# RWKV norm, GLA and merge of four branches in one stage

## The edit

One function, `gla_and_merge`, replaces `rwkv_finish`, `gla_prepare`, `turn_to_tokens`, `gla_scores`, `gla_scan`, `gla_finish` and `merge_branches`. The 32 merge tiles run by branch: Fourier (0) and convolution (3) first, then RWKV (1) and GLA (2). Each tile is cut into two halves of five matmul steps, and in TensorE's order steps of the RWKV norm and of GLA stand between the halves: the norm's and the gates' matmuls behind halves 0 to 3, one round of scores behind each of the halves 6 to 21, the turn at 22, the scan at 23 to 27, GLA's norm at 28. The first 16 tiles use one PSUM buffer (four banks) and GLA the other four banks; from tile 16 on the tiles alternate between two buffers. The scores use one PSUM buffer where they had two. The sums over branches are kept in `merged`; GpSimd adds to it. The activations and the first two weight tiles are loaded during the RWKV scan. `vpad` goes: the scan's matmuls write 64 rows of PSUM each. Loops of the merge are unrolled.

```diff
+    TILES = [(n, i) for n in (0, 3, 1, 2) for i in range(KD)]
+    NF, DENSE = len(TILES), 16
+    ROUND_AT, TURN_AT, SCAN_AT, NORM_AT = 6, 22, 23, 28
+    buf = lambda f: 0 if f < DENSE else f % 2
...
+            @block.tensor
+            def _(pe):
+                def half_tile(f, h):
+                    n, i = TILES[f]
+                    b = buf(f)
+                    free = f if f <= DENSE else f - 1
+                    if h == 0:
+                        if f >= 2:
+                            pe.wait_ge(w_in[f % 2], 16 * (f // 2))
+                        pe.wait_ge(gated, free)
+                        if f == DENSE + 1:
+                            pe.wait_ge(o_ready, 2)
+                    for k in range(5 * h, 5 * h + 5):
+                        if k == KD:
+                            pe.wait_ge(multiplied, free)
+                            if n == 1:
+                                pe.wait_ge(b_ready, 1)
+                            if n == 2:
+                                pe.wait_ge(c_ready, 1)
+                        for lo, hi in ((0, 512), (512, T)):
...
+                def score_round(n):
+                    pe.wait_ge(ql_ok, n + 1)
+                    if n == 0:
+                        pe.wait_ge(v_out, 3)
+                    if n >= 1:
+                        pe.wait_ge(copied, n)
+                    if n >= 2:
+                        pe.wait_ge(kl_ok, n - 1)
...
+                for j in range(2 * NF):
+                    half_tile(j // 2, j % 2)
+                    if j == 0:
+                        pe.wait_ge(y_ready, 1)
+                        head_sum(pe, m, wide, y).then_inc(y_mm, 1)
...
+                    if ROUND_AT <= j < ROUND_AT + NR:
+                        score_round(j - ROUND_AT)
...
+                    if SCAN_AT <= j < SCAN_AT + NT:
+                        for d in range(2):
+                            scan_step(j - SCAN_AT, d)
...
+            @block.scalar
...
+                sigmoid(0)
+                act.wait_ge(y_ready, 3)
+                act.activation(y2, y2, ACT.Sqrt).then_inc(y_rms, 1)
...
+                for j in range(ROUND_AT, 2 * NF):
+                    n, f = j - ROUND_AT, j // 2
+                    if 2 <= n and n + BUF < NR:
+                        decays(n + BUF)
+                    if j % 2:
+                        sigmoid(f)
...
+            @block.vector
...
+                for j in range(ROUND_AT, 2 * NF):
+                    n, f = j - ROUND_AT, j // 2
                     if n + 2 < NR:
                         query(n + 2)
-                    if 2 + BUF <= n + BUF < NR:
+                    if 2 <= n and n + BUF < NR:
                         start(n + BUF)
-                    copy(n)
+                    if j % 2:
+                        multiply(f)
+                    if n < NR:
+                        copy(n)
+                    if SCAN_AT <= j < SCAN_AT + NT - 1:
+                        for d in range(2):
+                            state(j - SCAN_AT, d)
...
@@ rwkv_scan
+                sp.dma_start(m.hT_back[:], m.hT_dram).then_inc(merge_in, 16)
+                for i in range(2):
+                    sp.dma_start(m.merge_ring[:, i, :], m.w_merge[i * NB]).then_inc(merge_in, 16)
```

More of the change, by code:

```diff
@@ L648, in _ @@
                             head_sum(pe, m, z, bonus).then_inc(bon_mm, 1)
[L651 to L672, removed]
 def rwkv_scan(nc, m, r):
@@ L1092, in _ @@
                                 grow_state(n, d)
[L1095 to L1133, removed]
 def rwkv(nc, m):
@@ L1174, in gla_prepare @@
[L1174 to L1241, removed]
-                    dve.wait_ge(exps, d + 1)
-                    dve.tensor_mul(r.qd[d][:], r.q[:], e1[:])
-                    dve.tensor_mul(r.kd[d][:], m.proj[:, GK, :], e2[:]).then_inc(prods, 1)
@@ L1259, in gla_scores @@
     asks = lambda ap, n: ap.rearrange("p (n two w) -> p n two w", two=2, w=width(n))[:, :, rounds[n][1], :]
-    with Tools(nc, "gla_scores") as a:
-        ring = lambda n: [a.sb(f"{n}_{b}", [P, T]) for b in range(BUF)]
-        diff, kl = ring("diff"), ring("kl")
-        ql = [a.sb(f"ql_{b}", [P, NT, H, HP]) for b in range(BUF)]
-        ps = a.ps("ps_gsc", [P, 2, 4, 512])
-        zeroed, from_mid, decay, ql_ok, kl_ok, sc_mm, copied, act_chain = a.sems(
-            "gzeroed", "from_mid", "gdecay", "ql_ok", "kl_ok", "gsc_mm", "gcopied", "gs_act")
-        with nc.Block() as block:
+    tiles = lambda ap: ap.rearrange("p (t i) -> p t i", i=P)
@@ new lines, in gla_and_merge, with _, tile @@
+    buf = lambda f: 0 if f < DENSE else f % 2
+    with Tools(nc, "gla_and_merge") as a:
+        two = lambda n, shape: [a.sb(f"{n}{d}", shape) for d in range(2)]
+        w, hT, pr = m.merge_ring, m.hT_back, m.proj
+        gate, part = a.sb("merge_gate", [P, 2, T]), a.sb("merge_part", [P, 2, T])
+        q, up = a.sb("g_q", [P, T]), a.sb("gla_up", [P, P])
+        cum, qd, kd = two("g_cum", [P, T]), two("g_qd", [P, T]), a.sb("g_kd", [P, 2, T])
+        end = two("g_end", [P, NT])
+        kdtok = a.sb("g_kdtok", [P, 2, NT, P])
+        sc = two("g_sc", [P, NT, H, P])
+        S0 = a.sb("gS0", [P, 2, BW])
+        late = a.sb("g_late", [P, BUF * NT * H * HP])
+        ql = [late[:, b * NT * H * HP:(b + 1) * NT * H * HP].rearrange("p (t h i) -> p t h i", t=NT, h=H)
+              for b in range(BUF)]
+        o = [late[:, d * 2 * T:(d + 1) * 2 * T].rearrange("p (c t) -> p c t", c=2) for d in range(2)]
+        S = [late[:, 4 * T + d * BW:4 * T + (d + 1) * BW] for d in range(2)]
+        Sfin = [kd[:, 0, d * BW:(d + 1) * BW] for d in range(2)]
+        inc = [kd[:, 1, d * BW:(d + 1) * BW] for d in range(2)]
+        vtok = flat(pr[:, U_:U_ + 2, :]).rearrange("p (t n) -> p t n", t=NT)
+        diff, kl = [pr[:, SB_ + b, :] for b in range(BUF)], [pr[:, SB_ + BUF + b, :] for b in range(BUF)]
+        x, l = [pr[:, SB_ + d, :] for d in range(2)], [pr[:, SB_ + 2 + d, :] for d in range(2)]
+        b, tail = pr[:, SB_ + 4, :], pr[:, SB_ + 5, :]
+        e1, e2, keep = pr[:, V_, :], pr[:, V_ + 1, :], pr[:, WA, :]
+        o2, sg = pr[:, SB_:SB_ + 2, :], pr[:, SB_ + 2:SB_ + 4, :]
+        y, y2 = m.branch[:, 2:4, :], m.branch[:, 4:6, :]
+        ps = a.ps("ps_merge", [P, 8, 512])
+        logit = lambda b: ps[:, 4 * b:4 * b + 2, :].rearrange("p k n -> p (k n)")
+        drive = lambda b: ps[:, 4 * b + 2:4 * b + 4, :].rearrange("p k n -> p (k n)")
+        work = ps[:, 4:8, :].rearrange("p k n -> p (k n)")
+        wide = ps[:, 4:8, :].rearrange("p (c k) n -> p c (k n)", c=2)
+        ps_o = [ps[:, 4 + d, 0:2 * P].rearrange("p (c t) -> p c t", c=2) for d in range(2)]
+        ps_S = [ps[:, 6 + d, 0:BW] for d in range(2)]
+        w_in, ahead = a.ring("wm_in", 2), a.sem("out_ahead")
+        done, gated, multiplied, added = a.sems("wm_done", "wm_gated", "wm_multiplied", "wm_added")
+        y_ready, y_mm, y_rms, b_ready = a.sems("y_ready", "y_sum", "y_rms", "b_ready")
+        (up_in, keep_set, up_mm, x_out, soft, cum_ok, exps, prods, v_mm, v_out, kd_mm, kd_out) = a.sems(
+            "gw_in", "gkeep_set", "gup_mm", "gx_out", "gsoft", "gcum", "gexps", "gprods", "gv_mm", "gv_out", "gkd_mm",
+            "gkd_out")
+        zeroed, from_mid, decay, ql_ok, kl_ok, sc_mm, copied = a.sems(
+            "gzeroed", "from_mid", "gdecay", "ql_ok", "kl_ok", "gsc_mm", "gcopied")
+        o_mm, S_mm, S_set, o_out, ctx_ok = (a.ring(n, 2) for n in ("go_mm", "gS_mm", "gS_set", "go_out", "gctx"))
+        states_in, states_out, o_ready, o_sum, o_rms, o_gate, c_ready, act_chain, dve_chain = a.sems(
+            "gstates_in", "gstates_out", "go_ready", "go_sum", "go_rms", "go_gate", "c_ready", "act_chain", "dve_chain")
+        with nc.Block() as block:
+            @block.sync
+            def _(sp):
+                for d in range(2):
+                    lo = GA + 32 * d
+                    sp.dma_start(up[lo:lo + 16, :], m.gla_a_up[0, d]).then_inc(up_in, 16)
+                def tile(f):
+                    n, i = TILES[f]
+                    sp.wait_ge(done, f - 1)
+                    sp.dma_start(w[:, f % 2, :], m.w_merge[i * NB + n]).then_inc(w_in[f % 2], 16)
+                for f in range(2, NF):
+                    tile(f)
+                    if f == 2:
+                        sp.wait_ge(zeroed, 1)
+                        for d in range(2):
+                            for h in range(4):
+                                sp.dma_start(S0[32 * h:32 * h + 32, d, 64 * h:64 * h + 64], m.state_gla[0, 0, d, h]
+                                             ).then_inc(states_in, 16)
+                    if 2 * f == SCAN_AT + 5:
+                        for d in range(2):
+                            sp.wait_ge(ctx_ok[d], 1)
+                            for h in range(4):
+                                sp.dma_start(m.new_gla[0, 0, d, h], Sfin[d][32 * h:32 * h + 32, 64 * h:64 * h + 64]
+                                             ).then_inc(states_out, 16)
+                    if f == DENSE + 6:
```

(221 more changed lines are left out.)

326 lines of the change are left out of this document (75 added, 251 removed).

## The program it belongs to

```python
y_ft = fourier_mixer(ft_u, grid)                 # branch 0
y_rw, fin_rwkv = rwkv7_mixer(...)                # branch 1: y = groupnorm(scan) ...; (y + bonus) * g
y_gl, fin_gla = gla_mixer(...)                   # branch 2
y_sc = short_conv_mixer(sc_b, sc_c, sc_x, w)     # branch 3
branches = jnp.stack([y_ft, y_rw, y_gl, y_sc], axis=2)
proj = jnp.einsum('blnc,ncd->blnd', branches, p['w_branch'])
gates = jax.nn.sigmoid(merge_logits.reshape(B, L, N_BRANCH, D_MODEL))   # h @ w_in, 4096 columns
merged = jnp.sum(gates * proj, axis=2)
return merged @ p['w_out'], fin_rwkv, fin_gla

def gla_mixer(q, k, v, a_dn, g, p, s0):          # both directions d
    log_a = log_sigmoid(a_dn[d] @ gla_a_up[d] + gla_a_b[d]) / 16
    b = cumsum(log_a)                            # within a chunk
    scores = einsum('ik,jk,ijk->ij', q, k, exp(b_i - b_j)), causal
    o = scores @ v + (q * exp(b)) @ S;  S = S * exp(b_last) + (k * exp(b_last - b)).T @ v
    o = o * rsqrt(mean(o * o) + eps) * gla_norm * silu(g)   # o of both directions added
```

## The kernel as it stood

| | |
|---|---|
| median of three runs | 2086.41 us |
| the profiled execution: time, span | 2088.11 us, 2086.5 us |
| TensorE busy (matmul) | 1823.7 us, 87% of the span |
| VectorE, ScalarE, GpSimd busy | 687.1, 308.9, 525.4 us |
| merge's logit matmuls (line 1548) | 284.1 us, 1024 instructions |
| merge's projection matmuls (line 1552) | 74.5 us, 256 instructions |

### Profiler output for the unedited kernel

One profiled execution on the slowest core, in us unless ns is written; L12 is line 12 of the kernel. 1 busy time (PEld: TensorE's weight loads), 2 busy tenths in 40 slices (PEclk: granted clock), 3 DMA queues, 4 the chain that ended last, 5 costly groups with the idle time before them and its releaser, 6 DMA issues. The chain is left out here.

```text
span 2086.5 us, 27541 instructions
## 1 busy us (share of the span) xinstructions
PE 1823.7 (87%) x9508; PEld 992.7 (48%) x9509; DVE 687.1 (33%) x1088; ACT 308.9 (15%) x617; POOL 525.4 (25%) x684
## 2 busy tenths in 40 slices
PE   6998998992356799999998849999999999999955
PEld 4444548991244455555545414444444444444422
DVE  3017313535595211111127622222222222222236
ACT  1004113222321000000012101111111111111101
POOL 0000003310330000000003334444444444444344
PEclk8999999995688899999999879999999999999988
DMA  9721110000001511111140059999979999799366
GB/s 380 268 97 45 51 46 17 7 4 0 0 0 53 194 63 52 61 63 63 38 150 21 11 189 397 397 399 401 394 289 391 395 400 385 288 404 400 141 243 261
DMA packets 110536, 389.04 MB, mean 186 GB/s; under 512 B 16487, under 2 KB 19143, under 8 KB 109946
## 3 DMA queue, kind: packets, MB, share of 16 engines
q1 hardware_dynamic: 79438, 292.29, 37.1%
q0 software_dynamic: 31024, 95.70, 12.1%
HBM read 342.95 MB, written 44.98 MB: 186 GB/s over the span
## 5 line engine op out<-in xcount | busy, mean ns | idle before, releaser
L2152 PE MATMUL ps_gu_b<-we_gu,merged 128*128 x1120 | 507.0, 596 | 13.2 <-DVE merged L2245 13.2
L2152 PEld LDWEIGHTS ps_gu_b<-we_gu,merged 128*128 128x128 f32 x1120 | 205.7, 191 | 253.2 <-issue 253.2
L1548 PE MATMUL ps_logit<-hT_back,w_merge_tiles 128*128 128x512 f32 (+1 forms) x1024 | 284.1, 436 | 19.6 <-DMA w_merge_tiles<-w_merge 19.6
L2077 POOL DMA_INDIRECT merged<-h_dram,idx_b x288 | 278.4, 967 | 77.1 <-issue 66.9
L2136 PE MATMUL ps_y_b<-we_dn,proj 128*128 x560 | 251.8, 592 | 1.1 <-ACT proj L2186 1.1
L1548 PEld LDWEIGHTS ps_logit<-hT_back,w_merge_tiles 128*128 128x128 f32 x1024 | 157.9, 192 | 143.1 <-issue 123.4
L2226 DVE TENSOR_TENSOR proj<-proj,ps_gu_b 128x256 f32<-128x256 f32 x70 | 29.5, 421 | 506.8 <-ACT proj L2177 506.8
L2136 PEld LDWEIGHTS ps_y_b<-we_dn,proj 128*128 128x128 f32 x560 | 106.3, 190 | 134.8 <-issue 134.8
L1580 DVE TENSOR_TENSOR merge_part<-merge_gate,ps_proj 128x640 f32<-128x640 f32 x32 | 26.3, 822 | 304.2 <-ACT merge_gate L1567 304.2
L2090 POOL DMA_DIRECT2D y_dram<-proj x70 | 41.3, 590 | 321.3 <-ACT proj L2182 321.3
L617 PE MATMUL ps_in<-hT,w_tiles 128*128 128x128 f32 (+1 forms) x384 | 107.1, 439 | 6.2 <-PEq L110 6.2
(11 more groups left out here) (387 smaller groups left out, 2029.3 us busy)
## 6 DMA issues: line engine op xcount, KB each, us to landing
we_gu<-we_gate SPq DMA_DIRECT2D x64, 1024.0 KB, 9.9
we_gu<-we_up SPq DMA_DIRECT2D x64, 1024.0 KB, 11.9
we_dn<-we_down SPq DMA_DIRECT2D x128, 512.0 KB, 5.6
y_dram<-proj POOLq DMA_DIRECT2D x70, 512.0 KB, 6.8
wmod<-w_mod SPq DMA_DIRECT2D x6, 4096.0 KB, 21.3
w_merge_tiles<-w_merge SPq DMA_DIRECT2D x32, 640.0 KB, 3.8
w_tiles<-w_mix SPq DMA_DIRECT2D x22, 512.0 KB, 3.8
merged<-h_dram,idx_b POOLq DMA_INDIRECT x288, 6.2
```

What stands on the lines that cost most here:

```text
L1548: pe.matmul(ps_l[:, b, lo:hi], w[:, b, k * P:(k + 1) * P], hT[:, k, lo:hi], start=(k == 0), stop=(k == KD - 1))
L2077: pool.indirect_dma_start(xg[:, b, g * D // Q:(g + 1) * D // Q], None, quarters, bass.IndirectOffsetOnAxis(ap=idx[:, b, g:g + 1], axis=0)) ...
L2152: mm = pe.matmul(ps_gu[:, b, :].rearrange("p (c n) -> p c n", c=2), xT[:, b, k, :], w_gu[:, bass.ds(slot, 1), k // 4, :, k % 4, :].rearran ...
```

## Expected

TensorE was taken to bound the merge, the stages ahead only their own chains. The joint stage, 350 + 72 + 25 = 447 us in place of 570, saves 123 us, taken as 121: 1965 us, between 1946 and 1990.

## On the chip

Faster: a run takes 6.3% less time than it did.

The changed kernel takes 1953.57 us (median of four runs, 1952.62 to 1958.6) against 2086.18 us before (here the median of four runs, where the table ahead has three): a ratio of 0.937, with a 95% interval of 0.935 to 0.939, or 132.6 us less. The profiled execution took 1953.06 us, with a span of 1951.4 us.

What follows compares the result with a forecast made beforehand.

Steps and rivals of the forecast that it cites:

- the 220 us: From 470 to 690 us, RWKV norm and GLA: TensorE busy 91 us at clock 0.70; the change puts this under the merge.
- GLA's matmuls at the full clock: GLA's own matmuls in the joint stage: 91 us at a clock of 0.70, estimated at 72 us at full clock.
- the case of a low clock: GLA's waits in TensorE's order hold the joint stage's clock at 0.79: 422 becomes 534 us, kernel about 2100; slower: chance 0.03.
- 350 + 72 + 25 = 447 us: Joint stage: 350 us of merge, 72 of GLA's matmuls, 25 of waits that do not hide, in place of 570 us.
- Half a merge tile and a round: One step on TensorE in the joint stage: half tile 5.4 us and round 2.4, so 7.8 us per step.
- 25 us forecast: Waits not hidden in the joint stage: 10 us at the sigmoid, 8 at the start, 7 for the rest.
- The sigmoid that stands behind the decays: In odd steps the sigmoid follows decays that VectorE releases late: about 2 us for each of five tiles, 10 us.
- The table loads named beside it: The sigmoid alternates with exponentials on ScalarE: two table loads of 1.28 us per tile, named with the 10 us.
- The start: Start of the joint stage (norm, gates, first rounds through one scratch of PSUM): should cost 8 us.
- 7 us for the rest: Remaining waits in the joint stage, not itemised: 7 us.
- eight stage borders: Borders between the old stages, said to go with the joint stage and early loads; no size given.
- a wait of 19 us for the merge's first weights: Wait for weights said to go, since activations and first weights now load during the RWKV scan: 19 us.

## Looking back

### Why the prediction was right

The forecast was 1965 us, 121 us less, between 1946 and 1990; measured were 1953.57 us, 132.6 us less. The direction, the cause and the range held; the gain was 12 us larger than forecast.

**The main cause.** The forecast said that the 220 us in which the norm and GLA ran by their own chains would go under the merge, and that TensorE's busy time would bound the joint stage. That is what happened: the two stretches of together 571.9 us became one of 435.9 us, of which TensorE is busy for 411.1 us. With the same stage but all of GLA's steps ahead of the merge tiles (in sequence, below), the kernel took 2044.0 us and the stage 523.8 us. Interleaving is thus worth 88 us of the stage's 136, and all else in the change 48. Of the 88, 64 us are idle time of TensorE that merge tiles now fill.

**The clock.** The forecast counted GLA's matmuls at the full clock, without a reason of its own, and gave the case of a low clock as its rival. GLA's and the norm's matmuls were busy for 90.93 us at a granted clock of 0.70 before, for 88.4 us at 0.75 with the stage in sequence, and for 62.8 us between the merge tiles, where the stage's clock is 0.99. From the run in sequence to the interleaved one TensorE's busy time in the whole stage falls from 434.9 to 411.1 us; these 24 of the 88 us are nearly all the clock. The route to a slower kernel, waits in TensorE's order that hold the clock at 0.79, did not come about: with waits of up to 1.9 us a tile it is 1.00 through the rounds from 540 us on. Only around the one wait of 7.7 us was it lower, 0.66 in the 10 us that hold most of it.

**The term that was mis-sized.** The sum said 350 + 72 + 25 = 447 us for the stage; measured were 348 + 63 + 25 = 436. GLA's matmuls, put at 72 us, were 9 us too long, for two reasons. A round was counted at its row's length of 2.40 us, but start to start it takes 2.17 us between merge tiles, since the end of one matmul overlaps the next: 3.7 us over sixteen rounds. And the forecast took the work as unchanged, while the scan's matmuls without padding take 0.22 us in place of 0.44 for each of twenty products, about 4 us. Half a merge tile and a round, put at 5.4 + 2.4 = 7.8 us, take 15.13 / 2 = 7.57 us where nothing waits (with the sigmoid moved, see the stalls). Another estimate stood in the kernel before: 90.93 us at a clock of 0.70 are 63.7 us at full clock. That it came so close is in part luck, as it does not know of the shorter scan.

The whole gain was 11.6 us larger than forecast. The stage's sum was 11 us too long, the stage before was 571.9 us and not 570, and the forecast took 121 us where its own sum gave 123; on the other side the medians of the whole kernel differ by 3 us less than the stages.

**The stalls.** The total was right, 25 us forecast and 24.8 measured, in part by luck, since the parts differ. The sigmoid that stands behind the decays was put at 10 us; TensorE waited 11.0 us for gates, nine times. With the sigmoid moved ahead of the decays the waits fell to 4.5 us and the stage to 428.8 us, so about 6.5 us came from that order and the rest from tiles outside the rounds. The table loads named beside it in the forecast had no share that shows between the rounds: they are as many after the swap, and no wait is left there. The start was put at 8 us and is 9.5: one wait of 7.7 us for the first masked copy, and 1.8 us of small ones. What was put at 7 us for the rest is 1.9 us for weights and 2.4 us that no row accounts for.

**The borders and the loads.** The forecast named eight stage borders and a wait of 19 us for the merge's first weights as gone, without a term for them in its sum. With the stage in sequence, where all but the interleaving is in place, the stage is 48 us shorter than before. By TensorE's waits in the two traces this is a balance: the wait ahead of the merge falls from 19.6 us to nothing, that ahead of the gates' matmuls from 20.1 to 1.7, that ahead of the turn from 29.2 to 1.6; the waits in the rounds of scores rise from 46.0 to 67.8 us; and TensorE's busy time falls from 439.2 to 434.9 us. These waits hold stage borders and zeroing, but also the chain itself (the end of the norm, the decays), so the borders alone are not sized.

The forecast read the 19 us as a wait for weights, and that is not what most of it was. The profile puts the wait down to the load because that came last. Rows of the kernel before (timeline of 670 to 692 us):

```profile
683.37 1.49 DVE L1476 TENSOR_TENSOR branch<-o_sum,o_gate 128x1280 f32<-128x1280 f32 x1
685.94 0.83 SPq L1527 DMA_DIRECT2D w_merge_tiles<-w_merge  x2
690.30 2.07 PE L1548 MATMUL ps_logit<-hT_back,w_merge_tiles 128*128 128x512 f32 x2 [19.58 <-DMA w_merge_tiles<-w_merge]
```

TensorE was idle from 670.7 us; VectorE worked on GLA's norm until 684.9 us, the loads were issued at 685.94 us, and the merge began 4.4 us later. So the end of GLA and the border made some 15 us of it. With the stage in sequence it is gone too: the first merge tiles there read branches that are ready before GLA, and they start at 643.57 us, right behind TensorE's last matmul for GLA. With the activations and the first weights loaded at the start of the interleaved stage, and not during the RWKV scan, the kernel took 1965.59 us, 12 us more than with them early: that is their price where TensorE has nothing else to do first.

The page "Perfetto Trace Analysis" of the Trainium skill, section "Optimization Strategy", says that a kernel whose most-contended engine changes over time may gain from interleaving its regimes. This case agrees: the rounds of scores filled VectorE to 96% (76.65 of 80 us), the merge filled TensorE to 99%, and interleaving was worth 88 us of the stage.

### What to carry to other kernels

When a stretch bound by a chain of small steps stands next to one that keeps TensorE full, cut the full one into pieces as long as the chain's steps and put the steps between the pieces; reorder the full one so that the pieces that do not need the chain come first. Estimate the joint stage as the sum of TensorE's busy times at the clock that the busy stretch is granted, busy time times granted clock for the stretch that idles (63.7 us here for 62.8 measured, a single case and close in part by luck), and add a stall for each place where an engine of the short path (here the sigmoid) stands behind work that is not yet due. Put the short path's instruction first in its engine's order: here that was 7 us of the stage and 3.7 us of the kernel's median, by moving two lines.

A wait that the profile puts down to a load may have had other work in it until shortly before: read what the engines did during the wait before pricing the load.

### What the runs showed of the hardware that was not expected

VectorE's instructions can take several times as long beside work of GpSimd. In the changed kernel, VectorE and GpSimd at the start of the stage (timeline):

```profile
472.29 3.30 POOL L1209 MEMSET g_late<- 128x3840 f32 x1
472.55 5.56 DVE L1500 TENSOR_SCALAR g_q<-proj 128x640 f32<-128x640 f32 x1
475.53 2.23 POOL L1211 MEMSET g_sc<- 128x2560 f32 x1
```

A scaling of 128x640 took 5.56 us, where another of the same shape in the same stage takes 0.49 us; it ended at 478.11 us, 0.35 us behind the second of these memsets (475.53 + 2.23 = 477.76 us). In the three other runs of the stage the same scaling began during the first memset too, took 3.38 or 3.39 us and ended about 0.35 us behind that one. By these ends it waited for one memset in three executions and for two in this one. And beside the keys' multiply (timeline of both engines further on):

```profile
523.41 1.48 DVE L1527 TENSOR_TENSOR branch<-branch,proj 128x1280 f32<-128x1280 f32 x1
523.63 7.14 POOL L1218 TENSOR_TENSOR proj<-proj 128x640 f32<-128x640 f32 x3 [43.35 <-ACT proj L1366]
524.92 2.72 DVE L1528 TENSOR_TENSOR branch<-branch,proj 128x1280 f32<-128x1280 f32 x1
527.57 4.54 DVE L1467 TENSOR_TENSOR g_late<-g_q,proj 32x320 f32<-32x320 f32 x4
535.07 1.96 DVE L1467 TENSOR_TENSOR g_late<-g_q,proj 32x320 f32<-32x320 f32 x4
```

The same product takes 1.48 us and 2.72 us, four scalings of a query 4.54 us, most of it beside GpSimd (until 530.77 us), and 1.96 us when it is idle. These stand ahead of the masked copy for which TensorE waited 7.7 us; how much of that wait they made was not tried. The page "SBUF — State Buffer" of the Trainium skill, section "Who interferes with whom", says that VectorE shares its second pair of SBUF ports with GpSimd: an instruction in a mode of VectorE that uses both pairs, which a scaling can enter, and one of GpSimd exclude each other, and whoever issues first holds the pair for the whole instruction; and a VectorE instruction with two inputs in SBUF contends with one of GpSimd that reads SBUF. The rows agree with both: the scaling beside memsets, and the products of two tensors beside GpSimd's product. The one execution with 5.56 us adds that a VectorE instruction can be passed by a second GpSimd instruction.

A switch of ScalarE's tables cost one load and nothing besides. From the changed kernel's timeline:

```profile
525.61 0.74 ACT L1366 ACTIVATE proj<-proj 128x640 f32<-128x640 f32 x1
526.37 1.28 ACT L1348 ACT_TABLE_LOAD   x1
527.66 0.70 ACT L1348 ACTIVATE merge_gate<-ps_merge 128x640 f32<-128x640 f32 x1
```

The load begins when the exponential ends, and the sigmoid begins when the load ends. The stage has 25 loads, 32 us, on an engine that is busy for 93.84 of 435.87 us; with the sigmoid ahead of the decays there are as many, and TensorE no longer waits for a gate between the rounds.
